# An eight-core encoder layer: conditioning sums moved into attention, a state scan moved to GpSimd, and loads issued before the barriers of the stages

## The chip, the cores and the metric

The kernel runs on all 8 cores of one Trainium2 chip, every core with its own piece of the sequence and no exchange between cores. The time is device microseconds (us) of the slowest core. The profile is of one execution, taken on its slowest core (core 5).

## What is computed

One encoder layer is applied to one long sequence of 16384 positions and to four of 4096, with the same weights and a conditioning vector for each:

```python
mod = silu(c) @ W_ada + b_ada        # -> shift1, scale1, gate1, shift2, scale2, gate2
h   = rmsnorm(x) * (1 + scale1) + shift1
q, k, v, u = split(h @ w_in)         # 1024 -> 2048 columns
attn = dilated_attention(rope(q), rope(k), v)      # 8 heads x 64, windows (128,1),(512,4),(2048,16)
ssm  = s5_bidirectional(u) + d_skip * u            # 32 groups, complex state of 64, both directions
g    = gelu(ssm); ssm = g * sigmoid(g @ w_glu + b_glu)
x   = x + gate1 * (concat(rmsnorm(attn), rmsnorm(ssm)) @ w_o)
h   = rmsnorm(x) * (1 + scale2) + shift2
x   = x + gate2 * ((silu(h @ w1) * (h @ w3)) @ w2)
y   = rmsnorm_final(x)
```

Each core owns 4096 positions. W_ada has 1024 rows and 6 x 1024 columns. The first 2048 columns (shift1, scale1) are needed before the projection, the other 4096 (gate1, shift2, scale2, gate2) not before the last stage.

## The kernel before

The five instruction streams (PE, DVE, ACT, POOL, SP) are written out by hand, and every dependence is a semaphore. The program has six stages, and `stage_end` closes each: every engine drains, adds one to a barrier and waits until all five have. So nothing of a stage, its first loads included, is issued before the slowest engine has ended the stage before. The tiles of a stage lie in SBUF over those of earlier stages, which is why loads wait for the barrier.

- **Stage 0** (`sp_0`, `act_0`, `dve_0`): ScalarE's queue issues 15 small parameter loads (the last is `ones_f`, L272), GpSimd's queue 20 more, and SP at once six loads of 1 MB (`wring`, L219): eight row blocks of W_ada's first half, then w_in. DVE and PE wait for all 15 small loads (`s_ld0` at 240) before their first instruction, DVE's L322. Then DVE builds the tables of the scan and sums silu(c) times the rows of W_ada into `acc` (L299, L302).
- **Stage a**, the projection: 24 tiles of other positions, of which only u is projected, then 8 own tiles and 4 halo tiles of 512 positions (all q/k/v/u, or k and v). In an own tile ACT drains the projection (`qraw` L803, `ud` L816), DVE applies the rotation (`t` L886, L891, `qko` L894) and GpSimd's queue stores q, k, v. Into the 8 own tiles the remaining half of W_ada is woven: GpSimd loads 32 blocks of 128x1024 (`wst`, L622), ACT scales each by silu(c) (L643), GpSimd adds it to `accw` (L631) and stores a sum after every 8 (`accd`, L636). ACT takes these in its own order, so a block that has not landed holds ACT.
- **Stage c1**, chunk states of S5: SP loads the tables `VD`, `Xs`, then `Uc` (the u of a group pair, four loads of 256 KB for each of 16 steps qq, three buffers) and the window table `Wl` in one load of 6 MB after the first step's (L1212). For each of 32 windows GpSimd builds `Dm` (L1230), PE makes `ps_e` and from it `ps_g` (L1245, L1258), ACT copies, and DVE multiplies by `Wl` with six accumulating instructions (`junkc`, L1300). At the end PE sums the stored `accd` over partitions (64 small matmuls, L1264) and DVE adds b_ada (`modc`, L1303).
- **Stage b**, attention: 4 head pairs of 48 groups, in order. In each group PE makes the scores (L1057), ACT the exponential `pT` (L1086), DVE multiplies by the mask into `pTm` (L1112), and PE, two groups behind, multiplies by v (L1074). At each of 16 ends of a unit ACT and DVE drain the sums (L1095, L1101, L1122, L1131, L1134). In front of its first group DVE combines the chunk states (`dve_c2_in`, L1318 to L1340); and behind the mask of each of the first 127 groups it does one step of the scan over 128 chunks, four small instructions that depend on one another (`dve_c2_step`, L1349 to L1354). SP loads k, q and v of the first two head pairs after the barrier. GpSimd only issues 44 DMAs that cast w1 and w3 to bf16 in DRAM (L1039).
- **Stage c3**, the output of S5: 32 steps, each storing `ysb` to `g_s` in DRAM on SP's queue. In steps 20 to 24 SP also issues the first five pairs of FFN weights (`sp_e_w13`).
- **Stage e**: 8 tiles of 512 positions of GLU, norms, w_o and FFN. At its start SP loads `gt`, the first tile's part of `g_s` (four loads of 256 KB in rows of 256 bytes), while GpSimd's queue loads residual rows (2 MB) and w2 (2 casting loads of 5.6 MB in all). DVE starts with `dve_e_gb(0)`, which waits for `gt` (L1914); PE and ACT wait for DVE.

## Time and profile before

| what | us |
|---|---|
| median of 3 runs (2694.98, 2697.68, 2914.4) | 2697.68 |
| the profiled execution | 2703.75 |
| its span on core 5, first to last instruction | 2702.2 |
| spans of the other seven cores | 2613.0 to 2693.9 |

Stages of core 5, from the barriers in the trace (us from the span's start):

| stage | from | to | length |
|---|---|---|---|
| 0 | 0 | 119.3 | 119 |
| a | 119.3 | 800.5 | 681 |
| of it the own tiles, last `ud` of one to that of the next | 445.8 | 717.7 | 38.8 each |
| c1 | 800.5 | 936.9 | 136 |
| of it DVE's 32 windows, first to last `junkc` | 840.0 | 929.3 | 89 |
| b | 936.9 | 1378.5 | 442 |
| c3 | 1378.5 | 1517.0 | 138 |
| e | 1517.0 | 2702.2 | 1185 |
| of it up to the first matmul with w2 | 1517.0 | 1717.2 | 200 |

PE is busy for 81% of the span, but a share over the whole span hides that stages differ: in stage e PE does nothing but matmuls, in the others each barrier and each first load leaves it idle. How long a stage takes, and what was waited for in it, has to be read stage by stage.

### The profile page before, as it was taken

What the parts mean: (1) busy time and instruction counts of PE and PEld (TensorE: products, weight loads), DVE (VectorE), ACT (ScalarE), POOL (GpSimd) and SP (SyncE); (2) the same over time, 40 slices, a digit from 0 to 9 for tenths busy, and PEclk for the clock granted to TensorE, in tenths of its full rate; (3) what the DMA queues carried; (4) which work ended last, traced back from release to release, by engine and by line L of the source; (5) the groups of instructions that cost most, each with busy time, mean ns of one, the idle gap of its engine ahead of it and who ended that gap; (6) DMA issues with size and microseconds to landing.
All of it is one profiled execution on the core that took longest, in us unless ns stands there. A gap on an engine that the chain in (4) does not pass through costs nothing.

```text
span 2702.2 us, 39200 instructions; the slowest of 8 cores (2613.0 to 2702.2 us)
## 1 busy us (share of the span) xinstructions
...
## 2 busy tenths in 40 slices
...
GB/s 184 214 284 300 283 265 151 173 184 165 162 85 280 149 208 110 156 121 25 88 180 136 174 76 128 91 192 89 191 90 192 89 191 90 190 91 179 56 164 32
DMA packets 233159, 419.49 MB, mean 155 GB/s; under 512 B 94656, under 2 KB 138720, under 8 KB 222848
## 3 DMA queue, kind: packets, MB, share of 16 engines
...
## 4 chain that ended last, share of the span: by engine, by line
PE 57%; DMA 17%; DVE 8%; issue 7%; ACT 4%; SPq 4%; POOL 2%; ACTq 0%; DVEq 0%; POOLq 0%
PE ps_h L1759 22%; PE ps_h L1782 11%; PE pj_ps L733 5%; DMA Us<-uo 5%; PE ps_fr L1739 4%; PE ps_acc L1074 4%; PE ps_s L1057 3%; DMA wst<-w_ada 3%; DMA g_s<-ysb 3%; PE pj_ps L730 2%; DMA gt<-g_s 2%; PE ps_g L1258 1%; DMA vd<-v_s 1%; SPq L1209 1%; DMA v_s<-vo 1%
## 5 line engine op out<-in xcount | busy, mean ns | idle before, releaser
L1759 PE MATMUL ps_h<-h2T,w 128*128 128x512 bf16 x2816 | 623.1, 381 | 7.2 <-ACT h2T L1860 4.6
L1685 POOL TENSOR_TENSOR sacc<-sacc,sqr 128x512 f32<-128x512 f32 x160 | 202.6, 1266 | 845.4 <-ACT sqr L1801 836.8
L1759 PEld LDWEIGHTS ps_h<-h2T,w 128*128 128x128 bf16 x2816 | 275.7, 98 | 352.7 <-issue 27.5
L1976 DVE TENSOR_TENSOR actT<-ps_h,silu 128x512 bf16<-128x512 f32 x176 | 121.7, 691 | 409.5 <-PE ps_h L1759 273.3
L1782 PE MATMUL ps_h<-actT,w_b 128*128 128x512 bf16 x1408 | 305.2, 380 | 0.0
L1086 ACT ACTIVATE pT<-ps_s 128x1024 bf16<-128x1024 f32 x192 | 196.7, 1026 | 204.6 <-PE ps_s L1057 186.2
L1074 PE MATMUL ps_acc<-pTm,vd 128*65 128x128 bf16 (+1 forms) x1280 | 191.6, 320 | 110.3 <-DVE acc L1122 44.6
L1879 ACT ACTIVATE silu<-ps_h 128x512 f32<-128x512 f32 x176 | 104.8, 595 | 377.1 <-PE ps_h L1759 350.2
L733 PE MATMUL pj_ps<-xn,win_b 128*128 128x512 bf16 x1088 | 250.5, 381 | 0.7 <-DVE vo L900 0.7
L1074 PEld LDWEIGHTS ps_acc<-pTm,vd 128*65 128x65 bf16 x1280 | 131.7, 151 | 190.4 <-issue 186.9
L1782 PEld LDWEIGHTS ps_h<-actT,w_b 128*128 128x128 bf16 x1408 | 137.7, 98 | 166.2
L1112 DVE TENSOR_TENSOR pTm<-pT,maskT 128x1024 bf16<-128x1024 bf16 x192 | 132.5, 690 | 110.5 <-ACT pT L1086 110.1
L733 PEld LDWEIGHTS pj_ps<-xn,win_b 128*128 128x128 bf16 x1088 | 106.0, 98 | 131.7 <-issue 12.4
L1057 PE MATMUL ps_s<-qT,kT 64*128 64x128 bf16 (+1 forms) x1152 | 142.9, 365 | 13.8 <-DMA qT<-qT_s 13.5
L1801 ACT ACTIVATE sqr<-xq 128x512 f32<-128x512 f32 x112 | 68.0, 626 | 203.6 <-DVE xq L1998 195.0
L1998 DVE SCALAR_TENSOR_TENSOR xq<-ps_h,modc,xq 128x512 f32<-128x512 f32 x64 | 48.1, 751 | 222.3 <-PE ps_h L1782 222.3
L864 DVE TENSOR_TENSOR utm<-pj_ps,rsb 128x512 f32<-128x512 f32 x96 | 65.6, 692 | 154.9 <-ACT uo L785 79.9
L733 PE MATMUL pj_ps<-xb,win_b 128*128 128x512 bf16 x576 | 134.0, 385 | 0.0
L763 ACT ACTIVATE xb<-xt 128x2048 bf16<-128x2048 f32 x60 | 113.5, 1899 | 27.9 <-DVEq L139 17.3
L1300 DVE SCALAR_TENSOR_TENSOR junkc<-ps_g,Wl 128x256 f32<-128x256 f32 x192 | 68.6, 421 | 75.3 <-DMA Wl<-W_s 54.5
L730 PE MATMUL pj_ps<-win_b,xn 128*128 128x512 bf16 x384 | 97.3, 410 | 1.6 <-DVE t L886 1.6
L785 ACT ACTIVATE uo<-utm,qkub 128x512 bf16<-128x512 f32 x96 | 65.9, 712 | 65.3 <-DMA Us<-uo 41.3
...
## 6 DMA issues: line engine op xcount, KB each, us to landing
...
w<-w1b SPq DMA_DIRECT2D x176, 256.0 KB, 3.2
w<-w3b SPq DMA_DIRECT2D x176, 256.0 KB, 4.0
...
Uc<-Us SPq DMA_DIRECT2D x64, 256.0 KB, 4.4
...
```

The source lines that it names most:

```text
L730: i = e.matmul(out=pj_ps[n % 4][:], lhsT=xn[b][:, kc, cc * 128:(cc + 1) * 128], rhs=win_b[:, kc, 1024:1536], start=(kc == 0), stop=(kc == 7))
L733: i = e.matmul(out=pj_ps[n % 4][:], lhsT=win_b[:, kc, col0:col0 + 128], rhs=x_b(ti)[:, kc, :] if is_oth[ti] else xn[b][:, kc, :], start=(k ...
L763: e.activation(out=x_b(ti)[:, ks, :], in_=xt[ti % 2][:, ks, :], func=AF.Copy).then_inc(s_xc, 1)
L1057: i = e.matmul(out=s_ps[n % 2][:, h, c0:c0 + w], lhsT=kT[p % 2][64 * h:64 * h + 64, sl(kbase, 128, d)], rhs=qT[p % 2][64 * h:64 * h + 64, ...
L1074: i = e.matmul(out=o_ap, lhsT=varr[d][p % 2][:, chunk, r, 65 * h:65 * h + 65], rhs=pTm[m % 3][:, h, cols_], start=(h, bank) not in started ...
L1086: e.activation(out=pT[n % 3][:], in_=s_ps[n % 2][:], func=AF.Exp, scale=0.125).then_inc(s_ex, 1)
L1112: e.tensor_tensor(out=pTm[n % 3][:], in0=pT[n % 3][:], in1=maskT[:].unsqueeze(1).to_broadcast([128, 2, 512]), op=ALU.mult).then_inc(s_pm, 1)
L1685: e.tensor_tensor(out=sacc[i % 2][:], in0=sacc[i % 2][:], in1=sqr[g % 2][:], op=ALU.add).then_inc(s_add, 1)
L1739: i = e.matmul(out=fr_bank("W", tt, fc)[:], lhsT=wo[:, kc, fc * 128:(fc + 1) * 128], rhs=rhs, start=(kc == 0), stop=(kc == 7))
L1759: i = e.matmul(out=h_bank(tt, 2 * j + wi)[:], lhsT=w13[k % NW][:, wi, kc, :], rhs=h2T[:, kc, :], start=(kc == 0), stop=(kc == 7))
L1782: i = e.matmul(out=h_bank(tt, 44 + fc)[:], lhsT=w2_b[:, j, fc * 128:(fc + 1) * 128], rhs=actT[:, j, :], start=(j == 0), stop=(j == NFC - 1))
L1976: e.tensor_tensor(out=actT[:, j, :], in0=h_bank(tt, 2 * j + 1)[:], in1=silu[k % 2][:], op=ALU.mult).then_inc(s_act, 1)
```

## The change

1. **Stage 0.** SP waits, after the first 1 MB load, until the 15 small loads have landed.
2. **The second half of W_ada.** The blocks, ACT's scaling, GpSimd's sums and the stores go out of stage a. The host hands the half over transposed (`waT`, 32 blocks of 128x1024). In attention ACT issues the 32 loads of 512 KB (`wat`), and DVE multiplies each by a row of silu(c) and sums it in one instruction with an accumulator, behind the mask of every fifth group. ACT computes that row (`srow`, one Silu) before its first exponential. The 64 matmuls at the end of c1 go.
3. **The scan.** `dve_c2_in` and the 127 steps go, instruction for instruction, from DVE to GpSimd (`pool_c2`), which runs them one after the other without regard to the groups. DVE writes the mask's product in place into `pT`. 14 of the 44 casts go into stage a (two in each of 7 own tiles), the other 30 between the scan's steps, one after every fourth.
4. **Joins.** `VD`, `Xs` and the first three steps of `Uc` are loaded at the end of stage a, `Wl` in four parts, each of two loads; k, q and v of the first head pair are loaded in c1 (behind steps 8 and 10 of `Uc`); three of the four `gt` loads are issued in c3 at steps 12, 20 and 28, and only the fourth after the barrier; one of five pairs of FFN weights goes behind it. In stage e GpSimd waits for `gt` before it issues its loads, and DVE starts with `dve_e_at(0)`.

The core of the diff:

```diff
@@ sp_0 @@
                 e.dma_start(out=wring[n % 6][:], in_=src).then_inc(s_wr[n % 6], 16)
+                if n == 0:
+                    e.wait_ge(s_ld0, 240)
@@ sp_a @@
+            e.wait_ge(s_us, 512)
...
+            for qq in range(3):
+                sp_uc(e, qq)
@@ pool_a @@
                 if is_own[ti]:
-                    pool_a_mod(e, 4 * (ti - NOTH))
-                    pool_a_mod(e, 4 * (ti - NOTH) + 1)
                     e.wait_ge(s_qk, unit0[ti] + 4)
...
+                if is_own[ti] and t < 9:
+                    for q in range(2):
+                        pool_cast(e, 2 * (ti - NOTH) + q)
...
-            e.wait_ge(s_acd, 64)
+            e.dma_start(out=mDc[:], in_=consts.ap()[:, 1280:1344]).then_inc(s_mD, 16)
+            e.wait_ge(s_mD, 16)
@@ act_a_tile @@
-                if is_own[ti] and k % 2 == 1:
-                    act_a_mod(e, 4 * (ti - NOTH) + k // 2)
@@ sp_c1 @@
+            for w in range(4):
+                for dr in range(2):
+                    qs = slice(16 * dr + 4 * w, 16 * dr + 4 * w + 4)
+                    e.dma_start(out=Wl[:, :, qs, :], in_=W_s.ap()[:, :, qs, :]).then_inc(s_wl[w], 16)
...
+            for qq in range(3, 16):
+                e.wait_ge(s_g, 2 * (qq - 2))
+                sp_uc(e, qq)
+                if qq == 8:
+                    sp_b_kq(e, 0)
+                if qq == 10:
+                    sp_b_v(e, 0)
@@ act_b @@
+            act_b_wat(e, 0)
+            act_b_wat(e, 1)
+            e.wait_ge(s_srow, 16)
+            e.activation(out=srow[:], in_=srow[:], func=AF.Silu).then_inc(s_srow, 1)
...
+                    if n % 5 == 4 and n // 5 < 30:
+                        act_b_wat(e, n // 5 + 2)
@@ dve_b @@
-            dve_c2_in(e)
...
-                    e.tensor_tensor(out=pTm[n % 3][:], in0=pT[n % 3][:], in1=maskT[:]...
-                    if n < 127:
-                        dve_c2_step(e, n)
+                    e.tensor_tensor(out=pT[n % 3][:], in0=pT[n % 3][:], in1=maskT[:]...
+                    if n % 5 == 2 and n // 5 < 32:
+                        k = n // 5
...
+                        e.scalar_tensor_tensor(out=wat[k % 2][:], in0=wat[k % 2][:], scalar=1.0, in1=srow[:], op0=ALU.mult,
+                                               op1=ALU.mult, accum_out=macc[:, k:k + 1]).then_inc(s_mw, 1)
@@ pool_c2 (steps) @@
+            for st in range(127):
...
+                if st % 4 == 3 and 14 + st // 4 < 44:
+                    pool_cast(e, 14 + st // 4)
@@ sp_c3 @@
-                if 20 <= g < 20 + NW:
+                if 20 <= g < 24:
                     sp_e_w13(e, g - 20)
+                if g in (12, 20, 28):
...
+                    sp_e_gt(e, 0, g // 8 - 1)
@@ sp_e, pool_e, dve_e @@
-            sp_e_gt(e, 0)
+            sp_e_gt(e, 0, 3)
+            sp_e_w13(e, 4)
...
         def pool_e(e):
+            e.wait_ge(s_gt, 64)
...
         def dve_e(e):
+            dve_e_at(e, 0)
             dve_e_gb(e, 0)
-            dve_e_at(e, 0)
```

ScalarE's order in the first own tile before, from the cast of the next tile's second half to the `ud` of this one (`wst`, `accw`: blocks of W_ada):

```order
L763 ACTIVATE xb<-xt 128x2048
L803 ACTIVATE qraw<-pj_ps,qkub 128x512
L643 ACTIVATE accw<-wst,silu_c 128x1024
L803 ACTIVATE qraw<-pj_ps,qkub 128x512 x2
L643 ACTIVATE wst<-wst,silu_c 128x1024
L803 ACTIVATE qraw<-pj_ps,qkub 128x512 x2
L643 ACTIVATE wst<-wst,silu_c 128x1024
L803 ACTIVATE qraw<-pj_ps,qkub 128x512 x2
L643 ACTIVATE wst<-wst,silu_c 128x1024
L773 ACTIVATE rsb<-ss_ps,epsc 128x512
L775 ACTIVATE rsb<-rsb 128x512
L816 ACTIVATE ud<-pj_ps,qkub 128x32x16 x4
```

And the same place now:

```order
L764 ACTIVATE xb<-xt 128x2048
L804 ACTIVATE qraw<-pj_ps,qkub 128x512 x7
L774 ACTIVATE rsb<-ss_ps,epsc 128x512
L776 ACTIVATE rsb<-rsb 128x512
L815 ACTIVATE ud<-pj_ps,qkub 128x32x16 x4
```

The four scalings, each behind a wait for a block, are gone from ScalarE's order.

SP's order from the last load of stage a into attention, before (`flc`, `maskfb`, `dsk`: small tables; `acc`: the stored sums of W_ada; the barriers stand ahead of `VD` and of the first `kT`):

```order
L1199 DMA VD<-P_s 64x288 x8
L1203 DMA Xs<-Xb_s 64x4096 x4
L1209 DMA Uc<-Us 128x2x512 x4
L1212 DMA Wl<-W_s 128x12288
L1209 DMA Uc<-Us 128x2x512 x8
L1214 DMA flc<-flcol 128x6
L1215 DMA maskfb<-consts 128x256
L1216 DMA dsk<-dskT 128x32
L1217 DMA acc<-accd 128x4x1024
L1209 DMA Uc<-Us 128x2x512 x52
L1010 DMA kT<-kT_s 128x6144
L1011 DMA qT<-qT_s 128x4096
```

And now, up to the end of c1 (the barrier stands ahead of the first `Wl`, the next one behind the last `Uc`):

```order
L558 DMA VD<-P_s 64x288 x8
L562 DMA Xs<-Xb_s 64x4096 x4
L533 DMA Uc<-Us 128x2x512 x12
L1216 DMA Wl<-W_s 128x3x512 x2
...
L1216 DMA Wl<-W_s 128x3x512 x6
L533 DMA Uc<-Us 128x2x512 x24
L984 DMA kT<-kT_s 128x6144
L985 DMA qT<-qT_s 128x4096
L533 DMA Uc<-Us 128x2x512 x8
L990 DMA vd_0<-v_s 128x3x2080
L992 DMA vd_0<-v_s 128x33x130
L994 DMA vd_0<-v_s 128x9x520
L533 DMA Uc<-Us 128x2x512 x20
```

24 loads moved ahead of the barrier, `Wl` ahead of `Uc` in the queue, and five loads of attention between those of `Uc`.

DVE's order at the start of attention, before (`hP`, `hQ`: products of a scan step; `Gx`: the states):

```order
L1340 COPY Gx<-cacc 128x2x16
L1112 TENSOR_TENSOR pTm<-pT,maskT 128x1024
L1349 TENSOR_TENSOR hP<-Gx,A 128x64
L1350 TENSOR_TENSOR hQ<-Gx,A 128x64
L1352 TENSOR_TENSOR hP<-hP,hQ 128x64
L1354 TENSOR_TENSOR Gx<-hP,Gx 128x2x2x16
L1112 TENSOR_TENSOR pTm<-pT,maskT 128x1024
```

And now:

```order
L1117 TENSOR_TENSOR pT<-pT,maskT 128x1024 x3
L1124 SCALAR_TENSOR_TENSOR wat,macc<-wat,srow 128x1024
L1117 TENSOR_TENSOR pT<-pT,maskT 128x1024 x3
L1132 COPY acc<-ps_acc 65x4x256
L1117 TENSOR_TENSOR pT<-pT,maskT 128x1024 x2
L1124 SCALAR_TENSOR_TENSOR wat,macc<-wat,srow 128x1024
```

The steps stand on GpSimd instead, where nothing but a cast comes between them:

```order
L1343 TENSOR_TENSOR hP<-Gx,A 128x64
L1344 TENSOR_TENSOR hQ<-Gx,A 128x64
L1346 TENSOR_TENSOR hP<-hP,hQ 128x64
L1348 TENSOR_TENSOR Gx<-hP,Gx 128x2x2x16
L647 DMA w1b<-w 1024x1x128
L1343 TENSOR_TENSOR hP<-Gx,A 128x64
```

## Rows read from the trace of the kernel before

**Rows 1.** Timeline of stage 0 (start us, us, what, idle before <-releaser).

```profile
35.16 0.21 DVE L322 COPY lst<-ldt 32x128 f32<-32x128 f32 x1 [33.93 <-DMA ones_f<-consts]
```

**Rows 2.** DMA issues, 0 to 50 us (queue, count, KB each, median us to landing).

```profile
Braw<-b_re POOLq DMA_DIRECT2D x1, 256.0 KB, 19.7
ident_b<-consts POOLq DMA_DIRECT2D x1, 32.0 KB, 12.3
```

**Rows 3.** Own tiles of stage a, busy time by window from `ud` to `ud`.

```profile
523.70:558.70 35.00, 32.68 (x171) 15.14 (x170) 28.73 (x35) 16.86 (x20) 16.82 (x15) 1.00 0.78 178
sum 271.90, PE 238.32 PEld 110.20 DVE 189.51 ACT 117.94 POOL 108.25; mean PE 34.05 PEld 15.74 DVE 27.07 ACT 16.85 POOL 15.46
```

**Rows 4.** Waits, 430 to 740 us (total us, times, longest us).

```profile
ACT wst L643 <- DMA wst<-w_ada: 38.9, 7, 8.2
PE sw_ps L707 <- ACT qraw L803: 32.5, 8, 7.3
```

**Rows 5.** The chain of waits that ended last: start us, us, what.

```profile
78.23 2.36 DVE acc L302
...
789.08 9.52 DMA v_s<-vo
...
926.69 9.54 PE ps_mod L1264 x64
...
940.22 35.06 DMA vd<-v_s
...
1520.58 43.33 DMA gt<-g_s
```

**Rows 6.** Waits, 800 to 940 us (stage c1).

```profile
DVE junkc L1300 <- DMA Wl<-W_s: 54.5, 1, 54.5
```

**Rows 7.** DMA issues, 800 to 940 us.

```profile
Wl<-W_s SPq DMA_DIRECT2D x1, 6144.0 KB, 29.2
```

**Rows 8.** Attention, busy time by window: the start, head pairs 0, 2 and 3.

```profile
936.90:975.50 38.60, 3.22 (x18) 1.40 (x19) 14.21 (x78) 2.98 (x3) 10.12 (x12) 0.50 1.02 225
975.50:1079.00 103.50, 79.68 (x608) 46.63 (x608) 77.45 (x242) 58.17 (x55) 19.87 (x24) 0.69 1.07 144
1182.70:1281.40 98.70, 76.42 (x612) 44.74 (x610) 69.52 (x181) 59.36 (x58) 0.00 (x0) 0.74 0.32 89
1281.40:1371.40 90.00, 73.63 (x596) 43.69 (x592) 49.03 (x60) 57.59 (x55) 0.00 (x0) 0.73 0.37 78
```

**Rows 9.** Groups by line, 940 to 1380 us (busy us, mean ns | idle before).

```profile
L1112 DVE TENSOR_TENSOR pTm<-pT,maskT 128x1024 bf16<-128x1024 bf16 x192 | 132.5, 690 | 110.5 <-ACT pT L1086 110.1
...
L1352 DVE TENSOR_TENSOR hP<-hP,hQ 128x64 f32<-128x64 f32 x127 | 28.6, 225 | 13.6 <-DVE hQ L1350 0.5
...
L1039 POOL DMA_DIRECT2D w1b<-w x20 | 17.5, 1353 | 70.9 <-DMA w1b<-w 63.2 <-issue 7.7
```

**Rows 10.** Timeline of GpSimd in stage a, instructions of 128x64 that depend on one another.

```profile
128.14 0.30 POOL L552 TENSOR_TENSOR wB<-Wt,Asq 128x64 f32<-128x64 f32 x1
128.58 0.32 POOL L552 TENSOR_TENSOR Wt<-wA,wB 128x64 f32<-128x64 f32 x1
```

**Rows 11.** Timeline of DVE and GpSimd in an own tile.

```profile
451.68 0.69 DVE L894 TENSOR_TENSOR qko<-t 128x512 bf16<-128x512 f32 x1
...
457.22 2.33 POOL L631 TENSOR_TENSOR accw<-accw,wst 128x1024 f32<-128x1024 f32 x1 [1.20 <-ACT wst L643]
...
457.37 2.74 DVE L894 TENSOR_TENSOR qko<-t 128x512 bf16<-128x512 f32 x1
```

**Rows 12.** Waits, 1378 to 1570 us (c3 and the start of e).

```profile
DVE sn L1914 <- DMA gt<-g_s: 53.2, 1, 53.2
ACT ysb L1489 <- DMA g_s<-ysb: 38.8, 21, 8.8
```

**Rows 13.** DMA issues, 1517 to 1620 us.

```profile
gt<-g_s SPq DMA_DIRECT2D x8, 256.0 KB, 6.3
w_b<-w POOLq DMA_DIRECT2D x2, 2816.0 KB, 39.1
```

More of the change, by code:

```diff
@@ L447, in build @@
         s_wal = [sem(f"s_wal{i}") for i in range(2)]
-        s_am = sem("s_am")
-        s_pa = sem("s_pa")
-        s_acd = sem("s_acd")
+        s_mw = sem("s_mw")
+        s_mD = sem("s_mD")
+        s_vd = sem("s_vd")
+        s_uc = [sem(f"s_uc{i}") for i in range(3)]
+        s_srow = sem("s_srow")
         N_TAB = 128
@@ L493, in build @@
             ud = sb("ud", [128, 4, 8, 512], BF16, pa2)
-            wst = [sb(f"wst{i}", [128, 1024], F32, pa2) for i in range(2)]
-            accw = sb("accw", [128, 1024], F32, pa2)
         pa.close()
@@ L527, in sp_a_cs, with sp_uc @@
             e.dma_start(out=cs_t[b][:, 1, :], in_=sinT.ap()[:, t * TA:(t + 1) * TA]).then_inc(s_cs[b], 16)
+        def sp_uc(e, qq):
+            for sg_ in range(4):
+                e.dma_start(out=Uc[qq % 3][:, sg_, :, :], in_=Us.ap()[sg_, 2 * qq:2 * qq + 2].rearrange(
+                    "g p n -> p g n")).then_inc(s_uc[qq % 3], 16)
         def sp_a(e):
@@ L545, in sp_a @@
                     sp_a_cs(e, ti + 2)
+            e.wait_ge(s_us, 512)
+            for comp in range(2):
+                for c2 in range(2):
+                    for j2 in range(2):
+                        a_ = ((0, 1), (3, 0))[comp][c2]
+                        e.dma_start(out=VD[64 * comp:64 * comp + 64, c2, j2, :, :].rearrange("p q k -> p (q k)"),
+                                    in_=P8_s.ap()[64 * j2:64 * j2 + 64, a_ * 288:(a_ + 1) * 288]).then_inc(s_vd, 16)
+            for comp in range(2):
+                for j2 in range(2):
+                    e.dma_start(out=Xs[64 * comp:64 * comp + 64, j2, :, :].rearrange("p q x -> p (q x)"),
+                                in_=Xb_s.ap()[64 * j2:64 * j2 + 64, comp * 4096:(comp + 1) * 4096]).then_inc(s_vd, 16)
+            for qq in range(3):
+                sp_uc(e, qq)
+            e.wait_ge(s_vd, 192)
+            for qq in range(3):
+                e.wait_ge(s_uc[qq], 64)
         def pool_tab(e):
@@ L954, in build @@
             pT = [sb(f"pT{i}", [128, 2, 512], BF16, pb) for i in range(3)]
-            pTm = [sb(f"pTm{i}", [128, 2, 512], BF16, pb) for i in range(3)]
+            srow = sb("srow", [128, 1024], F32, pb)
+            wat = [sb(f"wat{i}", [128, 1024], F32, pb) for i in range(2)]
             acc16 = sb("acc16", [65, 2, SEG], F32, pb)
@@ L1025, in sp_b @@
                     e.wait_ge(s_pvB, NG * (p + 1))
[L1026 to L1027 removed]
+                    sp_b_kq(e, p + 2)
                     sp_b_v(e, p + 2)
@@ L1033, in pool_b @@
             e.dma_start(out=maskT[:], in_=consts.ap()[:, 640:1152]).then_inc(s_mask, 16)
-            n = 0
-            for wsrc, wdst in ((w1, w1b), (w3, w3b)):
-                for j in range(NFC):
-                    if n and n % 11 == 0:
-                        e.wait_ge(s_wffn, 16 * n)
-                    e.dma_start(out=wdst.ap()[j], in_=wsrc.ap()[:, j * 128:(j + 1) * 128].rearrange(
-                        "(kc p) f -> p kc f", p=128)).then_inc(s_wffn, 16)
-                    n += 1
+            pool_c2(e)
         def pe_b(e):
@@ L1135, in dve_b @@
                                             op=ALU.add).then_inc(s_addB, 1)
-        s_vd = sem("s_vd")
-        s_mD = sem("s_mD")
+            e.wait_ge(s_mw, 32)
+            e.tensor_tensor(out=modc[:, 16:48], in0=macc[:], in1=cols[:, C_BADA + 16:C_BADA + 48],
+                            op=ALU.add).then_inc(s_dv0, 1)
+            e.wait_ge(s_dv0, 6)
+            e.scalar_tensor_tensor(out=sc12[:, 8:16], in0=modc[:, 32:40], scalar=1.0, in1=cols[:, C_N2:C_N2 + 8],
+                                   op0=ALU.add, op1=ALU.mult).then_inc(s_dv0, 1)
         s_den = sem("s_den")
         s_rden = sem("s_rden")
-        s_wl = sem("s_wl")
-        s_uc = [sem(f"s_uc{i}") for i in range(3)]
+        s_wl = [sem(f"s_wl{i}") for i in range(4)]
         s_uown = sem("s_uown")
```

169 lines of the change are left out of this document (65 added, 104 removed).

## Prediction

> **What bounds the kernel now.** I read the stage lengths first, then for each stage the waits, the chain of waits that ended last, and the busy time by window. The reader is to see four kinds of lost time.
>
> At the joins the kernel stands still for first loads. In stage 0 DVE's first instruction waits 33.9 us for the last of the small loads [rows 1], which compete with six loads of 1 MB and with the small ones of GpSimd's queue; of these the quick one took 12.3 us to land, the slow one 19.7 [rows 2]. In c1 DVE waits 54.5 us for `Wl`, counted from the end of stage a's work [rows 6]; the load alone takes 29.2 [rows 7]. In attention the chain holds 35.1 us for v, in stage e 43.3 us for `gt` [rows 5], and DVE's first instruction of e comes after 53.2 idle us [rows 12].
>
> In the own tiles PE is the bound, with holes: it is busy for 34.05 us of a mean 271.90 / 7 = 38.84 us. The quickest window took 35.00 us, with PE busy for 32.68 at a granted clock of 1.00 [rows 3]. ACT waited 38.9 us for blocks of W_ada, and PE 32.5 us for ACT's `qraw` behind it [rows 4].
>
> In attention PE and DVE share the bound. Head pair 3, without scan steps, took 90.0 us, pair 0 with 48 steps 103.5, pair 2 with 31 steps 98.7. PE's busy time hardly differs (73.6 to 79.7), DVE's falls from 77.5 to 49.0 [rows 8]. The row of pair 1 (103.7 us, 48 steps) reads like that of pair 0 and isn't shown.
>
> The FFN of stage e, 135 us for a tile and gapless, is the largest part, and no edit touches it.
>
> **The change part by part.** All terms are against the profiled execution, 2703.75 us.
>
> *Stage 0.* With one 1 MB load ahead of them instead of six, the small loads should land at about 16 us, between the 12.3 and the 19.7 of GpSimd's queue after an issue in the first 3 us [rows 2]: so between 14 and 23. DVE starts at 35.2 now [rows 1]; gain 35 - 16 = 19, range 12 to 21. The other five loads are issued then. DVE takes 2.36 us for each row block [rows 5] and spends nearly all of 40 to 80 us without a gap, so blocks at 4 to 5 us each from 16 us on arrive in time.
>
> *Own tiles.* Out go 32 scalings, 28 sums, 32 loads and 4 stores. ACT's and GpSimd's busy time costs nothing by itself, but ACT no longer waits, so PE's wait for `qraw` goes with it. I take the best window's 35.0 us: 8 x (38.84 - 35.0) = 31, and 30 with the 14 casts that come in. Bounds: 8 x (38.84 - 32.68) = 49 if only PE's work is left; 0 if another wait takes the place, or the casts (0.5 MB read each, with DRAM writes in small rows) hold up the stores.
>
> A second price went along: GpSimd's sum held up DVE. A `qko` of 0.69 us took 2.74 when a sum of 2.33 ran beside it [rows 11]. This goes too.
>
> *End of stage a and c1.* Stage a now ends behind a further small load on GpSimd, about 3 us, and behind 5.3 MB of loads that run beside the last stores, whose landing is the end of the stage (9.5 us for the last) [rows 5]. I take 7 us, range 0 to 12. In c1 the first `Wl` part (1.5 of 6 MB) should land after 29.2 / 4 = 7.3, say 9 us; DVE's 32 windows take 89 us, as now (table of stages); the 9.5 us of `ps_mod` [rows 5] and the add behind them go. So 9 + 89 + 2 = 100 us. Against it: k, q and v of pair 0 (6.5 MB) now stand in SP's queue between loads of `Uc`, for which PE waits. At the start of attention such loads filled the DMA engines (share 1.02) at 225 GB/s [rows 8], by which 6.5 MB is 29 us. Part of it fits into c1's idle DMA; bounds 0 and 29, I take 5. Net: 136.4 - 105 - 7 = 24, range 5 to 38.
>
> *Attention.* Start: the 38.6 us until the first product with v [rows 8] become a few dependent instructions and ACT's Silu with its table loads, which waits for a small load: I estimate 10.5, gain 28. Pairs: 127 steps cost 13.5 + 13.7 + 8.7 = 35.9 us on the path, 0.28 us each, for 4 x 0.225 = 0.9 us of DVE [rows 9]. The 32 new sums are 128x1024 with an accumulator; half of the 2.36 us for 128x2048 [rows 5] is 1.2 us each. At the same rate of exchange (0.28 / 0.9) they cost 32 x 1.2 x 0.31 = 12 us. So PE ends after 10.5 + 4 x 90 + 12 + 7 (last drain) = 389.5.
>
> GpSimd has to end by then too. Four instructions of 128x64 take 0.30 to 0.32 us, and a dependent one starts 0.14 us after the one before it ends [rows 10]: 4 x 0.31 + 3 x 0.14 = 1.66 us a step. The combining in front takes up to DVE's 14.2 us [rows 8], 22 at GpSimd's pace; 30 casts at 1.35 us [rows 9] 41. Undisturbed that is 22 + 41 + 127 x 1.66 = 274. But both engines now work from SBUF all the time. DVE reads two SBUF operands for 0.69 (mask) + 0.24 (a fifth of 1.2) + 0.1 of each 1.9 us. If GpSimd is shut out then, as DVE was in rows 11, an instruction meets it about every second time and waits some 0.35 to 0.45 us: 4 x 0.2 = 0.8 more a step. At 2.5 us: 22 + 41 + 318 = 381. The two ends are close together, so I add 5 us for what each does to the other: 394.5, gain 47, range 10 to 62.
>
> The Trainium skill ("SBUF — State Buffer", section "SBUF: two separate sides") says that VectorE and GpSimd share a port pair which is an exclusive lock: a DVE instruction with two SBUF inputs, or a GpSimd instruction, holds it to its end, and the other blocks fully. By that rule, which speaks against moving the scan, a step takes the 2.5 us taken here and more; without it the scan would end at 274 and the time would be 5 us less, 2535. The trace agrees with the rule in rows 11, where the 0.69 us instruction ended 0.56 us after GpSimd's.
>
> *c3.* Three `gt` loads in rows of 256 bytes now run beside the stores of `ysb`, for which ACT already waits 38.8 us in 21 waits [rows 12]. A `gt` load alone takes 6.3 us [rows 13] and a step 138 / 32 = 4.3, so each load lies beside one or two steps; if it makes these a third longer, it costs 2 us, 6 in all. Range 0 to 15; below nothing is not to be had, as one pair of FFN weights fewer takes off less than the three loads add.
>
> *Stage e.* Of the 47 us from the barrier (1517.0) to the landing of `gt` (1520.6 + 43.3, [rows 5]) one load remains, 6.3 us when nothing runs beside it [rows 13]. The 39.1 us of w2 in front of it are now behind it; w2 is needed 200 us after the barrier (table of stages). Gain 47 - 7 = 40, and 3 more as `dve_e_at` goes ahead: 43, range 33 to 46.
>
> Sum: 19 + 30 + 24 + 47 - 6 + 43 = 157. 2703.75 - 157 = 2547. The profiled execution was 6 us above the median of 2697.68, so the time should be about **2540 us**.
>
> **Rivals.**
>
> A. *The scan ends last.* At 2.9 us a step (each instruction meets DVE) it ends at 22 + 41 + 368 = 431, 36 us later than taken: 2576. At 3.3 it is 2627. For it: rows 11, and that DVE now starts its mask without a scan step behind it, so that it is in the port as often as PE allows. Against it: a step has about 1.25 us of its own, and DVE is idle for nearly half of a group.
>
> B. *The transfers are only moved.* The DMA engines are busy for 0.78 in the best own tile [rows 3] and full at the start of attention. If c1 pays the whole 29 us and the casts take back half of the tiles' gain: 2540 + 24 + 15 = 2579.
>
> C. *The other side: the scan is starved.* If a waiting GpSimd instruction loses each time DVE has another ready (mask, sum, drains, up to 1.2 us), an instruction waits a whole DVE one. At (0.31 + 0.14 + 0.69) x 4 = 4.6 us a step the scan ends at 22 + 41 + 584 = 647, 252 us later: 2792. It decides for slower from the step at which the other gains are gone: (394.5 + 157 - 63) / 127 = 3.85 us. Against it: in rows 11 the waiting engine got in right after the other's end.
>
> D. *Two waits are replaced by others.* If in the own tiles PE waits for DVE's rotation instead (27 us busy of 39 [rows 3]) and in stage 0 the small loads are slow by themselves: 2540 + 30 + 19 = 2589.
>
> **How the numbers follow.** My forecast has 0.60, A 0.18, B 0.11, D 0.07, C 0.04. The forecast's own range is 2505 to 2575, from the terms' bounds, which hardly all fall on one side. For 8 in 10 the range takes in B and D and the larger part of A: 2492 to 2612. A measurement of this kernel tells about 2%, 54 us, from no change, so faster is below 2644. Only A beyond 3.4 us a step and C lie above: faster 0.93, same 0.04, slower 0.03.
>
> **What would show it.** DVE's first instruction near 16 us; own tiles of 35 us with no wait of ACT but for PE; `junkc` starting 8 to 10 us after c1's barrier, and c1 near 105 us with some wait of PE for `Uc`; the first product with v about 10 us into attention and pairs of 92 to 94 us; GpSimd's steps at 2.5 us, ending within 15 us of PE's last product; DVE's first `gt` instruction within 10 us of the last barrier. It would be wrong if GpSimd's last step ends long after PE (A, C), if stage a's end or c1 keeps its length (B), or if the tiles stay at 38 us (D).

## The result, and the profile after

The changed kernel takes 2565.46 us in the median of its runs and 2565.41 in the profiled execution, against 2697.68 and 2703.75 for the kernel before. Some executions of either kernel (2914.4 before, 2774.25 now) fell into a slower state, in which the cores of a die show a lower granted clock, and the ratio of 0.9495, with a 95% interval of 0.9413 to 0.9577, is that of the others. The forecast was 2540, with 2492 to 2612 as its range. On another chip the same pair gave 0.9523 (0.9469 to 0.9577; run e12 below).

The slowest core is now core 2, so a difference between the two slowest cores mixes the change with the cores. The table therefore has two columns of gains: slowest core before (5) against slowest core now (2), and the median of all eight cores. The lengths come from the first and last start of one line in the trace of each core (first `Wt` memset, `ud`, load of `mD`, load of the mask tile, `Hs`, first GLU matmul).

| stretch | predicted gain | core 5 to core 2 | median of 8 cores |
|---|---|---|---|
| stage 0 | 19 | 17 | 16 |
| the 24 tiles ahead of the own ones | 0 | -2 | -5 |
| own tiles | 30 | 41 | 33 |
| last `ud` to c1's first load | -7 | -32 | -28 |
| c1 | 31 | 18 | 17 |
| attention | 47 | 44 | 45 |
| c3 and the start of e | 34 | 50 | 36 |
| rest of e | 3 | 2 | 4 |
| sum | 157 | 138 | 118 |

The chain of waits of the changed kernel on core 2 (start us, us, what) answers to [rows 1, 5]:

```profile
9.32 9.17 DMA ones_f<-consts
...
528.62 7.93 PE pj_ps L734 x36
...
700.11 32.85 DMA v_s<-vo
748.19 20.60 DMA v_s<-vo
...
799.97 8.91 DMA Uc<-Us
...
857.35 7.33 DMA Uc<-Us
...
895.30 14.84 DMA maskT<-consts
...
1423.53 4.60 DMA gt<-g_s
```

The small loads of stage 0 end at 18.5 us instead of 35.1. `wst`, the `ps_mod` of c1 and `vd` are gone from the chain, and of `gt` 4.6 us are left (43.3 in [rows 5]). What is new in it: the last stores of v in stage a take 20.6 us to land (9.5 in [rows 5]), 16 us of loads of `Uc` in c1, and 14.8 us for the mask tile of attention, a load that nobody waited for before.

The own tiles by window, as [rows 3]:

```profile
528.62:560.84 32.22, 32.02 (x168) 15.41 (x171) 23.94 (x35) 12.84 (x17) 6.33 (x9) 1.00 1.12 156
```

PE is busy for 32.0 of 32.2 us at a granted clock of 1.00, and on all cores the tiles take 32.1 to 32.5 us (two apart: 37.6 on core 2, 33.1 on core 6). There is nothing left to gain in them but PE's own work.

DMA issues from the last own tile to the end of stage a, changed kernel (665 to 770 us):

```profile
DMA packets 7112, 14.76 MB, mean 141 GB/s; under 512 B 1244, under 2 KB 4313, under 8 KB 6851
...
Uc<-Us SPq DMA_DIRECT2D x12, 256.0 KB, 28.2
v_s<-vo POOLq DMA_DIRECT2D x16, 130.0 KB, 20.5
```

and the kernel before (720 to 802 us):

```profile
v_s<-vo POOLq DMA_DIRECT2D x16, 130.0 KB, 11.9
```

The stores of v take 20.5 us in place of 11.9 while VD, Xs and Uc are loaded beside them, and DVE and the barrier wait for these stores. In this stretch the DMA engines are full (share 1.05) and still move little (129 GB/s), by the busy time by window:

```profile
700.00:740.00 40.00, 26.47 (x109) 11.31 (x110) 19.29 (x31) 4.81 (x7) 4.59 (x7) 0.83 1.05 129
```

They were full there before, too, in the first 42 us behind the last own tile, without these loads (shares 0.99 and 1.03, kernel before):

```profile
717.70:740.00 22.30, 22.30 (x145) 11.71 (x144) 20.24 (x25) 9.50 (x11) 20.49 (x37) 1.00 0.99 212
740.00:760.00 20.00, 19.71 (x97) 8.92 (x93) 16.27 (x24) 4.88 (x8) 3.72 (x5) 1.00 1.03 116
```

Waits in c1 and the start of attention, changed kernel:

```profile
DVE junkc L1302 <- DMA Wl<-W_s: 43.3, 1, 43.3
PE ps_g L1264 <- DMA Uc<-Us: 19.5, 3, 9.3
DVE pT L1117 <- DMA maskT<-consts: 15.6, 1, 15.6
ACT L1086 <- DMA srow<-cvec: 9.7, 1, 9.7
```

The wait for `Wl` (54.5 in [rows 6]) is now the wait for stage a's end: from the barrier it is 10 us. PE waits for Uc, as was feared, 19.5 us.

Groups by line in attention (895 to 1293 us; busy us, mean ns | idle before), beside [rows 9, 10]:

```profile
L1117 DVE TENSOR_TENSOR pT<-pT,maskT 128x1024 bf16<-128x1024 bf16 x192 | 139.7, 729 | 149.9 <-ACT pT L1092 132.7 <-DMA maskT<-consts 15.6 <-issue 0.7
L1348 POOL TENSOR_TENSOR Gx<-hP,Gx 128x64 f32<-128x64 f32 x127 | 72.3, 569 | 18.2
L1344 POOL TENSOR_TENSOR hQ<-Gx,A 128x64 f32<-128x64 f32 x127 | 68.7, 541 | 0.0
L1346 POOL TENSOR_TENSOR hP<-hP,hQ 128x64 f32<-128x64 f32 x127 | 65.7, 517 | 18.8 <-POOL hQ L1344 0.9
L1343 POOL TENSOR_TENSOR hP<-Gx,A 128x64 f32<-128x64 f32 x127 | 61.3, 482 | 13.9
L1124 DVE SCALAR_TENSOR_TENSOR wat<-wat,srow 128x1024 f32<-128x1024 f32 x32 | 42.3, 1321 | 0.0
```

A step's four instructions take 2.11 us in the mean and 0.40 idle between them, 2.51 in all (2.5 taken), where alone they take 0.32 each: in the records of all eight cores the mean is 0.32 to 0.33 us for those with no instruction of DVE beside them, and 0.62 to 0.75 for those beside a mask or a sum. The mask loses far less: 0.73 against 0.69 [rows 9].

Two instructions of the scan beside a sum, timeline of the changed kernel:

```profile
1000.34 0.32 POOL L1344 TENSOR_TENSOR hQ<-Gx,A 128x64 f32<-128x64 f32 x1
1000.60 0.69 DVE L1117 TENSOR_TENSOR pT<-pT,maskT 128x1024 bf16<-128x1024 bf16 x1 [0.86 <-ACT pT L1092]
1000.80 0.68 POOL L1346 TENSOR_TENSOR hP<-hP,hQ 128x64 f32<-128x64 f32 x1
1001.21 1.34 DVE L1124 SCALAR_TENSOR_TENSOR wat<-wat,srow 128x1024 f32<-128x1024 f32 x1
1001.62 1.12 POOL L1348 TENSOR_TENSOR Gx<-hP,Gx 128x64 f32<-128x64 f32 x1
```

L1346 ends 0.19 us after the mask, L1348 0.19 us after the sum. It is so throughout: of the 1119 scan instructions on the eight cores that begin while a mask runs, 99.7% end 0.15 to 0.25 us after it. The other way round, a mask that begins when an undisturbed scan instruction has 0.25 us or more still to run takes 0.83 us in the mean and ends 0.55 us after it; with less than 0.15 us to run the mask takes 0.69 to 0.72, as alone. So GpSimd can lose a whole instruction of DVE, and DVE's mask some 0.14 us.

Where DVE has several such instructions in a row, GpSimd waits for all of them. Timeline of the changed kernel at the end of a unit:

```profile
992.89 1.21 DVE L1144 TENSOR_TENSOR accsb<-accsb,acc 65x1024 f32<-65x1024 f32 x1
992.89 3.73 POOL L1346 TENSOR_TENSOR hP<-hP,hQ 128x64 f32<-128x64 f32 x1
994.02 0.68 DVE L1117 TENSOR_TENSOR pT<-pT,maskT 128x1024 bf16<-128x1024 bf16 x1
994.62 1.21 DVE L1124 SCALAR_TENSOR_TENSOR wat<-wat,srow 128x1024 f32<-128x1024 f32 x1
995.77 1.41 DVE L1117 TENSOR_TENSOR pT<-pT,maskT 128x1024 bf16<-128x1024 bf16 x2
```

L1346 outlasts four of them and ends 0.18 us after the first of the last two masks. On this core 9 of the scan's 508 instructions take 1.9 us or more.

GpSimd's waits in attention, changed kernel (895 to 1293 us):

```profile
POOL w1b L647 <- DMA w3b<-w: 14.6, 1, 14.6
```

This is one stop between two steps of the scan: the 41st cast waits until the 40 before it have landed, and the last of these is late. Five of the eight cores have this stop, with 13 to 18 us. On these the 40th cast went out between 0.1 us ahead of and 6.5 us behind the first of 16 loads that SP issues for c3 in attention (`Xt`, `Ys`, `VDT`), and took 22 to 25 us to land. On the other three it went out 2 to 7 us ahead of that load and landed in 5 to 7 us, and no gap between two steps is above 1.5 us.

DVE's first instruction on `gt` in stage e, timeline of the changed kernel:

```profile
1428.22 1.44 DVE L1918 CAST sn<-gt 128x512 bf16<-128x512 f32 x4 [2.29 <-DMA gt<-g_s]
```

It waits 2.3 us, not 53.2 [rows 12].

### The profile page after: what moved, and what is told of

Same layout as the page of the kernel before. It is cut to its first block, busy times and chain, and to the rows that moved or that the text cites. A ratio compares the mean times of both kernels' runs of the same rounds, so it can differ in the third digit from the quotient of the medians.

```text
span 2563.9 us, 38673 instructions; the slowest of 8 cores (2521.9 to 2563.9 us)
## 1 busy us (share of the span) xinstructions
PE 2155.0 (84%) x12010; PEld 1074.7 (42%) x12190; DVE 1188.0 (46%) x1990; ACT 1093.5 (43%) x1403; POOL 939.2 (37%) x1279
## 3 DMA queue, kind: packets, MB, share of 16 engines
q1 hardware_dynamic: 164544, 312.08, 43.5%
## 4 chain that ended last, share of the span: by engine, by line
PE 69%; DMA 12%; DVE 6%; issue 5%; ACT 4%; SPq 3%; POOL 0%; ACTq 0%; DVEq 0%; POOLq 0%
PE ps_h L1763 24%; PE ps_h L1786 12%; PE pj_ps L734 10%; PE ps_acc L1071 5%; DMA Us<-uo 5%; PE ps_fr L1743 4%; PE ps_s L1054 4%; PE pj_ps L731 3%; DMA g_s<-ysb 2%; DMA v_s<-vo 2%; PE gr_ps L692 2%; ACT pT L1092 1%; PE ps_fr L1731 1%; PE ps_fr L1722 1%; DVE acc L1132 1%
## 5 line engine op out<-in xcount | busy, mean ns | idle before, releaser
L1763 PE MATMUL ps_h<-h2T,w 128*128 128x512 bf16 x2212 | 500.9, 381 | 7.4 <-ACT h2T L1864 4.7
L1763 PEld LDWEIGHTS ps_h<-h2T,w 128*128 128x128 bf16 x2256 | 221.1, 98 | 282.4 <-issue 22.2
L1071 PE MATMUL ps_acc<-pT,vd 128*65 128x128 bf16 (+1 forms) x1280 | 186.9, 315 | 75.6 <-DVE acc L1132 38.8
L1117 DVE TENSOR_TENSOR pT<-pT,maskT 128x1024 bf16<-128x1024 bf16 x192 | 139.7, 729 | 149.9 <-ACT pT L1092 132.7
L1071 PEld LDWEIGHTS ps_acc<-pT,vd 128*65 128x65 bf16 x1280 | 129.0, 148 | 154.8 <-issue 151.7
L1054 PE MATMUL ps_s<-qT,kT 64*128 64x128 bf16 (+1 forms) x1152 | 142.1, 363 | 13.1 <-ACT pT L1092 9.8
L1763 PE MATMUL ps_h<-h2T,w13e 128*128 128x512 bf16 x549 | 126.0, 379 | 0.6
L804 ACT ACTIVATE qraw<-pj_ps,qkub 128x512 bf16<-128x512 f32 x80 | 54.8, 686 | 138.3 <-PE pj_ps L734 129.9
L1302 DVE SCALAR_TENSOR_TENSOR junkc<-ps_g,Wl 128x256 f32<-128x256 f32 x192 | 68.8, 421 | 81.2 <-DMA Wl<-W_s 43.3
## 6 DMA issues: line engine op xcount, KB each, us to landing
xt<-xothT SPq DMA_DIRECT2D x24, 2048.0 KB, 13.1
xt<-xaT SPq DMA_DIRECT2D x12, 2048.0 KB, 15.6
```

The lines of the kernel that those rows point to most:

```text
L1054: i = e.matmul(out=s_ps[n % 2][:, h, c0:c0 + w], lhsT=kT[p % 2][64 * h:64 * h + 64, sl(kbase, 128, d)], rhs=qT[p % 2][64 * h:64 * h + 64, ...
L1071: i = e.matmul(out=o_ap, lhsT=varr[d][p % 2][:, chunk, r, 65 * h:65 * h + 65], rhs=pT[m % 3][:, h, cols_], start=(h, bank) not in started, ...
L1117: e.tensor_tensor(out=pT[n % 3][:], in0=pT[n % 3][:], in1=maskT[:].unsqueeze(1).to_broadcast([128, 2, 512]), op=ALU.mult).then_inc(s_pm, 1)
L1763: i = e.matmul(out=h_bank(tt, 2 * j + wi)[:], lhsT=w13[k % NW][:, wi, kc, :], rhs=h2T[:, kc, :], start=(kc == 0), stop=(kc == 7))
```

## The experiments

The experiments ran on other chips than the first comparison (the kernel before takes 2647 to 2663 us there), and the end of stage a takes 101 us in the changed kernel there, not 111. So they are compared with each other and with e12: e1 to e4 are of one chip, e5 to e8 of a second, e9 to e12 of a third, each row from one profiled execution. Lengths are medians of the eight cores, in us: **end a** from the last `ud` to c1's first load, **Wl** from there to the first `junkc`, **junkc** from its first to its last start, **gap** to the first instruction on the exponential's line (before, and in e8 and e9, the exponential itself, in the others a table load 1.3 us ahead of it), **exp** from there to the last exponential, **scan** from its first to its last step, **lag** from the last step to c3.

| run | end a | Wl | junkc | gap | exp | scan | lag |
|---|---|---|---|---|---|---|---|
| before (first chip) | 83.8 | 38.1 | 87.1 | 21.0 | 417.1 | 299.6 | 125.2 |
| after (first chip) | 111.5 | 9.9 | 106.0 | 9.1 | 377.4 | 349.7 | 20.8 |
| e12, after again | 100.8 | 9.9 | 105.0 | 8.9 | 377.3 | 350.2 | 18.5 |
| e1, loads behind the barrier | 81.9 | 29.2 | 109.9 | 9.1 | 376.9 | 350.2 | 18.9 |
| e2, casts in the scan | 102.1 | 9.9 | 104.1 | 8.6 | 376.7 | 345.7 | 23.5 |
| e3, k, q, v at attention | 101.4 | 9.8 | 90.4 | 17.4 | 384.2 | 332.4 | 56.4 |
| e10, e1 and e3 | 83.6 | 29.1 | 96.5 | 18.6 | 384.6 | 332.6 | 56.0 |
| e4, mask of 8 columns | 102.3 | 9.9 | 106.0 | 9.1 | 350.7 | 272.4 | 74.3 |
| e11, sums of 8 columns | 102.0 | 9.9 | 104.6 | 9.1 | 365.0 | 298.8 | 60.6 |
| e5, scan on DVE | 100.2 | 9.9 | 104.5 | 8.9 | 420.8 | 295.5 | 127.8 |
| e8, mask and row early | 101.2 | 10.6 | 106.0 | 1.6 | 373.5 | 347.7 | 9.3 |
| e9, the same, store moved | 102.8 | 10.9 | 105.8 | 1.6 | 373.7 | 346.9 | 9.9 |

**The end of stage a and the joins: e1, e2, e3, e10, e12.** e1 moves the 24 loads back:

```diff
@@ sp_a @@
-            e.wait_ge(s_us, 512)
-            for comp in range(2):
...
-            for qq in range(3):
-                sp_uc(e, qq)
...
@@ sp_c1 @@
+            for comp in range(2):
...
                 if w == 0:
+                    for qq in range(3):
+                        sp_uc(e, qq)
```

> The changed kernel, but VD, Xs and the first three steps of Uc are loaded behind the barrier of c1 (VD, Xs, first part of Wl, Uc, rest of Wl) instead of at the end of stage a. Question: why does the end of stage a (last ud to the first load of c1) take 111 us in the median of the cores, when it took 83 before. Theory 1, the 24 loads share the DMA engines with the last stores of v: the end falls by about 20, to 88 to 92 us, and c1 (118 now) grows by 10 to 18, so the total moves little. Theory 2, the casts put into the own tiles leave a backlog: the end stays at 105 or more, and c1 grows all the same. Theory 3, the tiles come faster and so do their stores: as theory 2.

The end of a fell to 81.9, what it was before: theory 1. c1 grew by 19.3 us up to its first `junkc` and by 4.9 behind it, 24 where 10 to 18 was expected, so the loads at the end of a are worth 5 us. In e1's chain the last stores of v land in 8.1 us again:

```profile
668.92 19.70 DMA v_s<-vo
...
717.60 8.10 DMA v_s<-vo
```

e2 takes the casts out of stage a:

```diff
-                if is_own[ti] and t < 9:
-                    for q in range(2):
-                        pool_cast(e, 2 * (ti - NOTH) + q)
...
-                if st % 4 == 3 and 14 + st // 4 < 44:
-                    pool_cast(e, 14 + st // 4)
+                if (st + 1) * 44 // 127 > st * 44 // 127:
+                    pool_cast(e, st * 44 // 127)
```

> The changed kernel, with all 44 casts between the steps of the scan and none in stage a. Theory 2 of the end of stage a (backlog of casts): last ud to c1 falls from 111 to 90 us or less. Theory 1 (the 24 loads): it stays within 5 us of 111. In both the own tiles stay at 32.1 us, as PE is the bound there, and the scan ends about 12 to 15 us later (14 more casts), so that attention (397 now) becomes up to 10 us longer.

The end of a stayed at 102, so the casts are not its cause; the tiles stayed at 32.1. That the scan would end 12 to 15 us later was a miss: it took 345.7 us, no longer than with 30 casts. GpSimd's records show why: the 14 more casts cost some 0.7 us each, but the stop for a late cast, 12 to 19 us on six cores of e12, is missing on six cores here, and the other two stop for 6 and 8 us.

e3 loads k, q and v of the first head pair at the start of attention:

```diff
-                if qq == 8:
-                    sp_b_kq(e, 0)
-                if qq == 10:
-                    sp_b_v(e, 0)
@@ sp_b @@
+                    for i in range(2):
+                        sp_b_kq(e, i)
+                        sp_b_v(e, i)
```

> The changed kernel, with k, q and v of the first head pair loaded at the start of attention as before, not in c1. Theory 1, the 6.5 MB in SP's queue hold up the loads of Uc: c1 falls from 118 us to 102 to 106, PE's wait for Uc (19.5 us) goes, and attention (397) grows by 25 to 30. Theory 2, c1 is slow because its loads of Wl in eight pieces stand in front of Uc: c1 stays at 115 or more.

c1's windows fell by 14.6 us (theory 1; PE's wait for Uc is 7.7 in one place), but attention grew by only 15.4, gap and exp together, not 25 to 30.

```profile
PE ps_g L1261 <- DMA Uc<-Us: 7.7, 1, 7.7
```

So the loads of k, q and v in c1 are worth about 1 us. The scan is 18 us shorter here, mostly because no core stops for a late cast. e10 makes both edits, and e12 is the changed kernel itself on the same chip, both with several executions:

> The changed kernel again, as the measure for the other runs of this chip: 5 to 6% faster than the kernel before; last ud to c1 101 to 111 us, first to last exponential 377, own tiles 32.1.

> The changed kernel with e1 and e3 together: VD, Xs and the first steps of Uc behind the barrier of c1, and k, q, v of the first head pair behind that of attention. Theory 1, these transfers only move their time between the joins, because the DMA engines are full from the last own tile to the first head pair: the time from the last ud to the last exponential stays within 8 us of the changed kernel's (about 605), and the kernel within 10 us of it. Theory 2, the loads ahead of the barriers are worth the 24 us of c1 and the 28 us at the start of attention that the prediction put in: the kernel is 40 to 60 us slower than the changed one.

From the last `ud` to the last exponential it is 612 us against 602 (sums of the rows of the table). The ratios to the kernel before are 0.9570 (0.9515 to 0.9626) and 0.9523 (0.9469 to 0.9577). The two intervals overlap, so the time alone does not tell the two apart; by the lengths these loads ahead of the barriers together are worth some 10 us, just over theory 1's bound, and nothing like the 40 to 60 of theory 2.

**The scan on GpSimd and the port: e5, e4, e11.** e5 puts the scan back on DVE:

```diff
@@ dve_b @@
+            dve_c2_in(e)
             e.wait_ge(s_mask, 16)
...
+                    if n < 127:
+                        dve_c2_step(e, n)
@@ pool_b @@
-            pool_c2(e)
+            for n in range(14, 44):
+                pool_cast(e, n)
```

> The changed kernel, with the combining of the chunk states and the 127 steps of the scan back on DVE (behind the mask of the first 127 groups, as before) and 30 casts alone on GpSimd in attention; everything else as changed. From the first to the last exponential the changed kernel takes 377 us (median of the cores), the kernel before 417, of which 22 were one wait for v. Theory 1, the scan on DVE costs the path 0.28 us a step: 377 + 36 = 413 us here, and the first exponential does not come later, but the first mask does, by 14 us less what it waits for the mask tile now; in all attention is 35 to 50 us longer. Theory 2, the gain of attention came from the loads alone, and the port paid back what DVE gained: it is less than 20 us longer.

Attention became 43.5 us longer (theory 1): the move is worth that, 0.34 us of the path for each step, with the sums on DVE too, which the kernel before did not have there.

e4 cuts the mask to 8 columns, e11 the sums:

```diff
-in0=pT[n % 3][:], in1=maskT[:].unsqueeze(1).to_broadcast([128, 2, 512])
+in0=pT[n % 3][:, :, 0:4], in1=maskT[:, 0:4].unsqueeze(1).to_broadcast([128, 2, 4])
```

> The changed kernel, with DVE's mask cut to 2 x 4 of 1024 columns, so that most of the mask is left out of the computation. The scan's step on GpSimd takes 2.47 us in the changed kernel (351 us for 126 steps less the casts). Theory 1, DVE's instruction with two SBUF operands shuts GpSimd out: the step falls to 1.7 to 1.9 us and the scan ends 75 to 95 us earlier. Theory 2, the step is slow by itself (operands with strides, semaphores): it stays above 2.3. Attention as a whole falls by less than 15 us, since PE sets its end.

```diff
-e.scalar_tensor_tensor(out=wat[k % 2][:], in0=wat[k % 2][:], scalar=1.0, in1=srow[:], ...
+e.scalar_tensor_tensor(out=wat[k % 2][:, 0:8], in0=wat[k % 2][:, 0:8], scalar=1.0, in1=srow[:, 0:8], ...
```

> The changed kernel, with DVE's sums over the blocks of W_ada cut to 8 of 1024 columns (most of gate1, shift2, scale2 and gate2 is left out), their loads as before. The prediction priced the 32 sums at 1.2 us of DVE and 0.37 us of the path each, 12 us in all. Theory 1, that price: first to last exponential 363 to 369 us instead of 377, and the scan on GpSimd ends 5 to 15 us earlier. Theory 2, the sums fit into DVE's idle time: 374 to 377.

Without the masks the scan took 78 us less, without the sums 51 less. One of its four instructions, in e4:

```profile
L1346 POOL TENSOR_TENSOR hP<-hP,hQ 128x64 f32<-128x64 f32 x127 | 48.4, 381 | 18.8 <-POOL hQ L1344 0.9
```

and in e11:

```profile
L1346 POOL TENSOR_TENSOR hP<-hP,hQ 128x64 f32<-128x64 f32 x127 | 56.0, 441 | 18.8 <-POOL hQ L1344 0.9
```

The same instruction takes 517 ns in the changed kernel, with the same idle time before it (18.8 us in all): what falls is its own length. Added up over the 508 instructions, what each takes above the 0.318 us of an undisturbed one is 103 us in e12, 39 in e4 and 67 in e11 (medians of the cores). So the masks lengthen the scan by 64 us and the sums by 36. The rest of the 78 and the 51, some 15 us each, is the stop for a late cast, which six cores of e12 have and no core of e4 and e11: there the scan is further on, the 40th cast goes out 20 to 39 us ahead of SP's loads for c3 and lands in 4 to 8 us, and the longest gap between two steps is 1.8 us.

An undisturbed step is 4 x 0.318 + 0.40 = 1.67 us by these records (1.66 taken). Two sizes were missed. A sum costs the scan 36 / 32 = 1.1 us, not 0.2 to 0.5: each holds up GpSimd for nearly its whole 1.2 us. And without the mask attention itself became 27 us shorter, where less than 15 was expected: the mask is not only a guest in the port but stands in the path of PE. The price of the sums on the path, 12.3 us, is as predicted.

**What made an own tile long: e6, e7.** Two edits of the kernel before:

```diff
-e.tensor_tensor(out=accw[:], in0=accw[:], in1=wst[n % 2][:], op=ALU.add)
+e.tensor_tensor(out=accw[:, 0:8], in0=accw[:, 0:8], in1=wst[n % 2][:, 0:8], op=ALU.add)
```

> The kernel before, with GpSimd's sum of the W_ada blocks cut to 8 of 1024 columns (most of gate1, shift2, scale2, gate2 is left out). The 8 own tiles take 36.8 us each in the median of the cores before (38.8 on the slowest), 32.1 in the changed kernel. Theory 1, ACT's wait for blocks makes the tile long: it stays at 36 to 38 us. Theory 2, GpSimd's sum of 2.35 us, which shuts DVE out, makes it long: it falls to 32 to 34 us.

```diff
+            m = 1024 if n < 2 else 8
-            e.dma_start(out=wst[n % 2][:], in_=w_ada.ap()[... 2048 + cb * 1024:3072 + cb * 1024])
+            e.dma_start(out=wst[n % 2][:, 0:m], in_=w_ada.ap()[... 2048 + cb * 1024:2048 + cb * 1024 + m])
```

> The kernel before, with the loads of the W_ada blocks cut to 8 of 1024 columns from the third block on, while ACT's scaling and GpSimd's sum keep their size (the sums are wrong by what is not loaded). Theory 1, ACT's wait for blocks: the tile falls to 32 to 34 us, with GpSimd's sums in place. Theory 2, GpSimd's sum: it stays at 35 to 38 us.

From the last `ud` of one tile to that of the next it is 33.28 us in e6, 34.78 in e7 and 32.15 in the changed kernel (means of seven tiles, medians of the cores; 36.9 in the kernel before on the first chip). Theory 2 had its way in e6, and in e7 the tile came out just below its bounds. What is left in e7, GpSimd's sums and ACT's scalings, costs a tile 34.78 - 32.15 = 2.6 us; what is left in e6, the loads and the same scalings, 33.28 - 32.15 = 1.1 in the median (0.4 to 2.7 by core). So the scalings are worth 1.1 at most, and the sums 1.5 to 2.6. With the sums and no waits for loads (e7) `qko` takes 1289 ns, without sums (e6) 692:

```profile
L895 DVE TENSOR_TENSOR qko<-t 128x512 bf16<-128x512 f32 x51 | 65.7, 1289 | 5.3
```

```profile
L894 DVE TENSOR_TENSOR qko<-t 128x512 bf16<-128x512 f32 x52 | 36.0, 692 | 5.4
```

**The start of attention: e8, e9.** The mask tile moves into c1, and ACT's Silu goes, since stage 0 has these numbers already and stores them to DRAM:

```diff
@@ sp_0 in e8, start of sp_a in e9 @@
+            e.dma_start(out=bass.AP(silu_d, 0, [[1, 128], [128, 8], [1, 1]]), in_=silu_c[:].unsqueeze(2), ...)
@@ sp_b @@
-                    e.dma_start(out=srow[:], in_=bass.AP(cvec, 0, [[0, 128], [1, 1024]]))
+                    e.dma_start(out=srow[:], in_=bass.AP(silu_d, 0, [[0, 128], [1, 1024]]))
@@ act_b @@
-            e.wait_ge(s_srow, 16)
-            e.activation(out=srow[:], in_=srow[:], func=AF.Silu).then_inc(s_srow, 1)
@@ pool_c1 @@
+            e.dma_start(out=maskT[:], in_=consts.ap()[:, 640:1152]).then_inc(s_mask, 16)
```

> The changed kernel, with the mask tile loaded in c1 and the row of silu(c) loaded ready from DRAM, where stage 0 stores it, so that neither the mask's landing (DVE waits 15.6 us) nor ACT's Silu (ACT waits 9.7 us for its row) stands in front of attention. Theory 1, these two waits set the start: the first exponential comes 3 to 4 us after the last instruction of c1 (9.1 now), and attention is 6 to 12 us shorter from c1's end to its own. Theory 2, the scan on GpSimd ends last as soon as PE is earlier (its last step now ends 11 us ahead of PE's end in the median, 5 on the closest core): attention is less than 6 us shorter, and the last exponential comes more than 10 us before c3.

> As e8 (mask tile loaded in c1, the row of silu(c) loaded ready from DRAM), but the row is stored at the start of stage a instead of in stage 0, where the store in SP's queue made stage 0 10 us longer in e8. Theory 1: stage 0 is 102 us again, and the kernel is 8 to 12 us faster than the changed one, as attention is from c1's end to its own in e8 (385 against 396). Theory 2, the scan on GpSimd takes part of it back, as its last step now ends less than 10 us ahead of PE's end: 3 to 8 us.

In both the first exponential comes 1.6 us after c1's last instruction, and attention became 11 us shorter, as theory 1 has it; the scan's lag fell to 9 to 10 us, and on two cores of e8 it is 3.4 and 3.6: there the scan ends 4 us after PE's last product with v, so there is little more to gain here before the scan has to be made shorter (in e8 and e9 it holds a stop of 8 to 15 us for a late cast). But neither kernel is faster. In e8 stage 0 took 112 us in place of 102. In e9 it took 102 again, but the tiles ahead of the own ones took 322 us in place of 302, and e9 as a whole is at 0.9570 (0.9524 to 0.9616) of the kernel before, against 0.9523 for the changed one. The store of 1024 single elements, 4 KB, took

```profile
DMA to landing us min/median/max: 26.8/26.8/26.8
```

to land, with the loads of x in the same queue behind it. A version with the early mask tile and a store that holds up nothing was not run; from the rows of e9 it would save 11 us at most.

## Why the prediction came out as it did

The forecast of 2540 is 25 us below the measured 2565, inside its range. That it came so near is in part luck. Between the slowest cores the end of stage a and c1 fell short by 25 and 13 us, and the own tiles and the start of e gave 11 and 16 more than taken. Most of these 27 is what made core 5 a slow core before: in the medians of the cores the gain is 118 us and not 157, and on another chip 127 (2663 x (1 - 0.9523)).

*The step that failed: the joins around c1.* "I take 7 us, range 0 to 12" for the end of stage a: it cost 28 to 32 here, and some 20 on the chip of e1. "I take 5" for k, q and v in the queue between loads of Uc: by e3 it was 15. So c1 gained 17 and not 31, and the two together lost 10 where a gain of 24 was forecast. The reason is that of rival B, which had 0.11 (the casts, its other half, took nothing back): the DMA engines were full, so a load that is issued earlier makes another transfer later. The prediction went by the DMA share of the own tiles and of attention's start, not by that of the halo tiles with their stores of v, where the loads were put (0.99 and 1.03 before). e1 and e3 show the trade, 19 us against 24 and 15 against 15, e10 both at once. The Trainium skill ("DMA: Bandwidth & Descriptors", section "Issuing engines are not separate DMA queues") says that transfers issued by SP, ScalarE and GpSimd interleave on the same 16 engines, whichever engine issued them. The trace agrees: loads in SP's queue took the landing of GpSimd's stores from 11.9 to 20.5 us.

*Own tiles, 30 predicted, 33 in the median and 41 between the slowest cores.* The mechanism was right, but I took the best window of before, 35.0 us, as the floor, and that tile still had GpSimd's sums in it: e7, with the sums and no wait for loads, gives just this 34.8. The floor was PE's busy time, 32.0; the prediction had PE's work (32.68) as the bound of the term only. The trace of before shows it on other cores: the quickest tiles of cores 1 and 6 took 32.1 us.

*Attention, 47 predicted, 44 to 45 measured.* The length of 394.5 us is met by 397.4 on core 2 and 395.8 in the median, with parts that differ: moving the scan is worth 43 (36 taken), the sums cost 12.3 (12), and the start was 5 us longer than taken, because DVE waits 15.6 us for the mask tile, a load of GpSimd's queue that v had hidden and that I did not list. From the first product with v to the last a head pair takes (397.4 - 15.8 - 6.9) / 4 = 93.7 us on core 2, within the 92 to 94 forecast. GpSimd's step is 2.51 us (2.5), and the scan ends 14 us ahead of PE's last product with v on core 2 (8 to 36 on the eight cores), so rivals A and C did not come about. C's mechanism is there, though, where DVE has several instructions in a row (the 3.73 us above); it is rare, as DVE is idle for 155 of the 397 us. That DVE's masks and sums make the step 2.5 and not 1.66 is shown by e4 and e11, and by the lengths with and without one beside. The rule of the Trainium skill quoted ahead ("SBUF — State Buffer", section "SBUF: two separate sides") agrees with the trace in both directions: GpSimd's instruction ends 0.18 us after DVE's mask, and a mask that begins early in an instruction of GpSimd ends 0.55 us after that.

*Stage 0, 19 predicted, 16 to 17 measured:* the loads landed at 18.5 us, not 16. *c3 and e, 34 predicted, 36 in the median:* DVE's wait for `gt` was the price, and it is nearly gone; c3, to its last `ysb`, takes 130 us in the median where it took 127.5 (6 more taken). Rival D, with its two parts, did not come about. The slowest core of before had longer own tiles and a longer c3 than the median core, so a part of its gain (138 against 118) is that of one slow core.
